# Second mixer of a two-layer decoder step: an earlier snapshot, a reordered last turn, and the row norm on silu(z)

**Trace summary.** The page is one execution under the profiler, slowest core; times in us unless marked ns, Lnnn a source line. Parts: engine busy times, 40 slices in busy tenths (PEclk is TensorE's granted clock), DMA queues, the critical chain, the costliest instruction groups (busy, mean ns, idle before and its releaser), DMA issues.

```text
span 882.6 us, 18897 instructions
## 1 busy us (share of the span) xinstructions
PE 847.2 (96%) x7049; PEld 830.7 (94%) x7049; DVE 717.7 (81%) x1245; ACT 546.6 (62%) x1123; POOL 188.6 (21%) x147
## 2 busy tenths in 40 slices
PE   5999999999999999999999999999999999999996
PEld 4999899999999999999999999999999999999996
DVE  4578899969997789998886888888888887764635
ACT  6567758554874477665755666666666666453334
POOL 5403540334133321560001111111111111000000
PEclk9989999999999999999999999999999999999998
DMA  7336627555465446734616666666666666333202
GB/s 175 100 102 198 185 80 234 152 147 148 142 200 161 111 118 195 220 101 119 171 49 141 147 144 144 144 145 148 155 159 158 153 154 151 120 109 101 76 1 97
DMA packets 170802, 122.60 MB, mean 139 GB/s; under 512 B 5864, under 2 KB 156016, under 8 KB 170144
## 3 DMA queue, kind: packets, MB, share of 16 engines
q1 hardware_dynamic: 123876, 76.15, 30.2%
q10 hardware_dynamic: 38756, 30.61, 11.5%
q0 software_dynamic: 8080, 14.64, 9.4%
HBM read 95.35 MB, written 12.14 MB: 122 GB/s over the span
## 4 chain that ended last, share of the span: by engine, by line
PE 50%; DVE 18%; issue 9%; ACT 6%; DMA 4%; DVEq 0%; ACTq 0%; SPq 0%
PE pair L2384 14%; PE pair L2452 9%; PE pair L2663 5%; PE pair L2725 5%; PE bank L2663 5%; PE bank L2725 4%; DMA raw<-in_sc_w_in 3%; ACT whi L1215 3%; DVE wlo L2049 3%; DVE acc L2078 2%; PE pair L2734 2%; DVE acc L1524 1%; PE bank L2384 1%; DVE zh L2244 1%; PE bank L2545 1%
## 5 line engine op out<-in xcount | busy, mean ns | idle before, releaser
L2384 PE MATMUL pair<-hhi,whi 128*128 128x260 f32 x656 | 135.5, 288 | 0.0
L2384 PE MATMUL pair<-hhi,wlo 128*128 128x260 f32 x656 | 132.7, 284 | 0.0
L2384 PE MATMUL pair<-hlo,whi 128*128 128x260 f32 x656 | 132.3, 283 | 0.0
L680 POOL DMA_DIRECT2D wlo<-raw x54 | 46.6, 865 | 304.9 <-ACT wlo L1217 304.8
L2384 PEld LDWEIGHTS pair<-hhi,whi 128*128 128x128 f32 x656 | 101.9, 190 | 2.5 <-DVE acc L1524 1.5
L2384 PEld LDWEIGHTS pair<-hlo,whi 128*128 128x128 f32 x656 | 101.9, 190 | 0.0
L2384 PEld LDWEIGHTS pair<-hhi,wlo 128*128 128x128 f32 x656 | 101.6, 190 | 0.0
L716 ACT ACTIVATE whi<-raw 128x1024 fp32r<-128x1024 f32 x60 | 63.2, 1053 | 42.7 <-DMA raw<-in_ssd_w_in 35.8
L1394 DVE TENSOR_TENSOR wlo<-raw,whi 128x1024 fp32r<-128x1024 f32 x56 | 69.1, 1242 | 1.5 <-ACT whi L716 0.8
L629 POOL TENSOR_TENSOR sample<-sample 128x1024 f32<-128x1024 f32 x16 | 48.9, 3056 | 90.0 <-DVE sample L1693 90.0
L1215 ACT ACTIVATE whi<-raw 128x512 fp32r<-128x512 f32 (+1 forms) x87 | 56.4, 649 | 13.1 <-PE pair L2734 7.5
(11 more groups left out here) (377 smaller groups left out, 2783.3 us busy)
## 6 DMA issues: line engine op xcount, KB each, us to landing
raw<-in_sc_w_in SPq DMA_DIRECT2D x64, 512.0 KB, 4.4
raw<-in_ssd_w_in SPq DMA_DIRECT2D x40, 512.0 KB, 4.1
wlo<-raw POOLq DMA_DIRECT2D x54, 256.0 KB, 4.8
abc<-a_rows ACTq DMA_DIRECT2D x16, 512.0 KB, 4.8
sample<-in_state_ssm ACTq DMA_DIRECT2D x16, 512.0 KB, 4.5
out_new_ssm_s<-sample ACTq DMA_DIRECT2D x16, 512.0 KB, 5.7
raw<-in_ssd_w_out SPq DMA_DIRECT2D x16, 512.0 KB, 4.3
raw<-in_sc_w_out SPq DMA_DIRECT2D x16, 512.0 KB, 3.7
```

Source lines behind the costliest of these rows:

```text
L680: pool.dma_start(form_half(wlo, item, 0).bitcast(F32), form_src(*item), accum_op=ALU.add).then_inc(low_in[item[1]], 16)
L2384: mm = pe.matmul(b, w[:, slot, k * P:(k + 1) * P], h[:, k, cols], start=(k == 0 and i == 0), stop=(k == KT - 1 and i == 2))
```

**Old kernel.**

| what | before |
|---|---|
| median of three runs | 885.65 us |
| the profiled execution, its own time | 885.54 us |
| its span in the trace | 882.6 us |
| granted TensorE clock, share of full speed | 0.993 |
| TensorE matmul busy | 847.2 us (96%) |
| VectorE busy | 717.7 us (81%) |
| ScalarE busy | 546.6 us (62%) |
| chain that ended last: TensorE, VectorE, ScalarE, DMA | 50%, 18%, 6%, 4% |

**Reference program.**

```python
def short_conv_mixer(h, buf, w_in, conv_w, w_out):
    proj = h @ w_in                      # 1024 -> 4 x 2048
    bg, cg, xin, z = (proj[..., i * D_SC:(i + 1) * D_SC] for i in range(4))
    conv, new_buf = causal_dwconv(cg * xin, buf, conv_w)   # 3 taps
    y = bg * conv * jax.nn.silu(z)
    return y @ w_out, new_buf

# in the layer loop
out_p, b_p = short_conv_mixer(rmsnorm(yp, norm_w[i]), zero_buf, ...)
yp = yp + out_p
...
y_prompt = rmsnorm(yp, final_norm_w)
```

**Change tried.** Four things are done. In each double turn ScalarE takes snapshot t ahead of rounding R3. The last turn begins like a double turn, with S1, A1, A2, S4 and S2, and multiplies z's whole chunk after them instead of first; forms, snapshots and VectorE's work around it follow that order. In every turn VectorE multiplies silu(z) by r1 before the convolution and the result by the convolution after it. The final residual adds the PSUM result to xT in two additions, where it was two products with r1 and one addition.

```diff
 def double_turn(j):                       # ScalarE
                 form_high(j, "Z2")
+                snapshot(j, "t")
                 form_high(j, "R3")
-                snapshot(j, "t")
                 form_high(j, "R4")
...
+                form_high(j + 1, "S4")
+                form_high(j + 1, "S2")
+                snapshot(j, "u2")
                 if is_double(j + 1):
...
                 else:
                     form_high(j + 1, "Z")
-                    form_high(j + 1, "S2")
-                    snapshot(j, "u2")
-                    form_high(j + 1, "S4")
                     silu_z1(j)
                     form_high(j + 1, "S3")
 def last_single():                        # ScalarE
                 first_tap1(j - 1)
+                snapshot(j, "y")
                 form_high(j, "G")
                 snapshot(j, "s")
-                silu_z1(j)
-                snapshot(j, "y")
                 form_high(j, "A22")
+                snapshot(j, "t")
                 out_high(0)
-                snapshot(j, "t")
                 for r in range(4):
                     y_high1(r)
+                silu_z1(j)
                 snapshot(j, "u")
 def residual(base, half, i):              # VectorE
-                scaled = zh[:, i % 2, :]
-                dve.tensor_tensor(scaled[:, 0:TH], bank[2 * i][:, 0:TH], r1[:, 0:TH], ALU.mult)
-                dve.tensor_tensor(scaled[:, TH:T], bank[2 * i + 1][:, 0:TH], r1[:, TH:T], ALU.mult).then_inc(scaled_done, 1)
-                dve.wait_ge(scaled_done, k + 1)
-                dve.tensor_tensor(xT[:, k, :], xT[:, k, :], scaled, ALU.add).then_inc(out_evac, 1)
+                dve.tensor_tensor(xT[:, k, 0:TH], xT[:, k, 0:TH], bank[2 * i][:, 0:TH], ALU.add)
+                dve.tensor_tensor(xT[:, k, TH:T], xT[:, k, TH:T], bank[2 * i + 1][:, 0:TH], ALU.add).then_inc(out_evac, 1)
 def conv1(j):                             # VectorE
+                dve.wait_ge(sl_done, j + 1)
+                dve.tensor_tensor(c2, th[:, :], r1, ALU.mult).then_inc(weighed_done, 1)
                 dve.wait_ge(tapa_done, j + 1)
...
-                dve.wait_ge(sl_done, j + 1)
-                dve.tensor_tensor(c2[:, 0:SEQ], th[:, 0:SEQ], cv[:, 0:SEQ], ALU.mult)
-                dve.tensor_tensor(c2[:, SEQ:T], th[:, SEQ:T], cv[:, DEC1:CONV1:TAPS1], ALU.mult).then_inc(c2_done, 1)
+                dve.wait_ge(weighed_done, j + 1)
+                dve.tensor_tensor(c2[:, 0:SEQ], c2[:, 0:SEQ], cv[:, 0:SEQ], ALU.mult)
+                dve.tensor_tensor(c2[:, SEQ:T], c2[:, SEQ:T], cv[:, DEC1:CONV1:TAPS1], ALU.mult).then_inc(c2_done, 1)
 def double_turn(j):                       # VectorE; form_low(j + 1, "Z") goes from before S2 to the end, S4 to its place in the other turns
-                    form_low(j + 1, "S4")
+                form_low(j + 1, "S4")
...
-                if not is_double(j + 1):
-                    form_low(j + 1, "Z")
                 form_low(j + 1, "S2")
...
                 if not is_double(j + 1):
-                    form_low(j + 1, "S4")
+                    form_low(j + 1, "Z")
 def last_turn(j):                         # TensorE, new; the waits are left out of this cut
+                product(j, "S1", 0, bank[5], ...)
+                product(j, "A1", 0, xbank(j), ...)
+                product(j, "A2", 0, bank[6], ...)
+                product(j, "S4", 0, bank[5], ...)
+                product(j, "S2", 0, xbank(j), ...)
+                pe.wait_ge(zr_done, j)
+                whole_chunk(j, "Z", 0)
+                product(j, "S3", 0, xbank(j), ...)
+                whole_chunk(j, "G", 2)
+                product(j, "A22", 0, xbank(j), ...)
```

More of the change, by code:

```diff
@@ L86 @@
 SINGLE_STEPS = ["Z", "P1", "P5", "P2", "P6", "P3", "P7", "G", "P4"]
+LAST_STEPS = ["P5", "P1", "P2", "P3", "P6", "Z", "P7", "G", "P4"]
 DOUBLE_STEPS = ["P5", "P1", "P2", "P3", "P6", "Q5", "P7", "Q1", "P4", "Q6", "Q2", "Q7", "Q3", "Q4"]
@@ L95, in numbered @@
     return {item: n + 1 for n, item in enumerate(item for part in lists for item in part)}
-STEP = numbered([(j, what) for what in (DOUBLE_STEPS if is_double(j) else SINGLE_STEPS)] for j in range(1, TILES))
-SNAP = numbered([(j, what) for what in (["y", "s", "t", "y2", "u", "s2", "t2", "u2"] if is_double(j) else ["s", "y", "t", "u"])]
+STEP = numbered([(j, what) for what in (DOUBLE_STEPS if is_double(j) else SINGLE_STEPS if j == 1 else LAST_STEPS)] for j in range(1, TILES))
+SNAP = numbered([(j, what) for what in (["y", "s", "t", "y2", "u", "s2", "t2", "u2"] if is_double(j) else ["s", "y", "t", "u"] if j == 1 else ["y", "s", "t", "u"])]
                 for j in range(1, TILES))
@@ L115, in forms_made @@
     return own + [(j + 1, f) for f in (["S1", "A1", "A2", "S4", "S2", "R1", "S3"] if is_double(j + 1) else
-                                       ["S1", "A1", "A2", "Z", "S2", "S4", "S3"])]
+                                       ["S1", "A1", "A2", "S4", "S2", "Z", "S3"])]
 def lows_made(j):
@@ L123, in lows_made @@
         return own
-    return own + [(j + 1, f) for f in (["S1", "S4", "S2", "R1"] if is_double(j + 1) else ["S1", "Z", "S2", "S4"])]
+    return own + [(j + 1, f) for f in (["S1", "S4", "S2", "R1"] if is_double(j + 1) else ["S1", "S4", "S2", "Z"])]
 ENTRY = [(1, f) for f in ("Z", "A", "S1", "S2", "S4", "S3")]
@@ L351, in hybrid_step @@
         zr_done, tapa_done = sem("zr_done"), sem("tapa_done")
-        pair2_done, neg_done, scaled_done = sem("pair2_done"), sem("neg_done"), sem("scaled_done")
+        pair2_done, neg_done, weighed_done = sem("pair2_done"), sem("neg_done"), sem("weighed_done")
         low_in = {f: sem(f"low_in_{f}") for f in ADDED_LOW}
@@ L2127, in corner22, with z_row @@
                 dve.tensor_tensor(xin2, snap_in["u"], snap_in["y"], ALU.add).then_inc(c22_done, 1)
-            def first_rows(j):
-                row, dec = row_of(j)
+            def z_row(j):
                 dve.wait_ge(step_done, STEP[j, "Z"])
@@ L2134, in first_rows @@
                 dve.tensor_tensor(zr[:, TH:T], bank[1][:, 0:TH], r1[:, TH:T], ALU.mult).then_inc(zr_done, 1)
-                form_low(j, "G")
-                form_low(j, "A22")
-                corner11(j)
             def last_rows(j):
@@ L2152, in first_single @@
             def first_single():
-                first_rows(1)
+                z_row(1)
+                form_low(1, "G")
+                form_low(1, "A22")
+                corner11(1)
                 corner12(1)
@@ L2172, in last_single @@
                 gate1(TURNS - 1)
-                first_rows(TURNS)
-                out_low(0)
+                form_low(TURNS, "G")
+                corner11(TURNS)
+                form_low(TURNS, "A22")
                 corner12(TURNS)
-                cache_row(TURNS)
-                corner22(TURNS)
                 for r in range(4):
                     y_low1(r)
+                out_low(0)
+                cache_row(TURNS)
+                z_row(TURNS)
+                corner22(TURNS)
                 out_low(1)
@@ L2740, in block_of, with first_turn @@
                 return buf[:, 4 * k:4 * k + 4, n * TH:(n + 1) * TH]
-            def single_turn(j):
-                first, second = ("A", "A") if j == 1 else ("A1", "A2")
+            def first_turn():
+                pe.wait_ge(zr_done, 1)
+                whole_chunk(1, "Z", 0)
+                pe.wait_ge(xin_free, 2)
+                product(1, "A", 0, xbank(1), block_of(hhi, 0, 0), block_of(hlo, 0, 0), True)
+                pe.wait_ge(mix_lo, 1)
+                product(1, "S1", 0, bank[5], fhi[:, 1, :, :], flo[:, 1, :, :], True)
+                pe.wait_ge(bg_free, 2)
+                product(1, "A", 1, bank[6], block_of(hhi, 1, 0), block_of(hlo, 1, 0), True)
+                pe.wait_ge(snap_done, SNAP[1, "s"])
+                pe.wait_ge(mix_lo, 2)
+                product(1, "S2", 0, xbank(1), fhi[:, 0, :, :], flo[:, 0, :, :], False)
+                pe.wait_ge(snap_done, SNAP[1, "y"])
+                product(1, "S4", 0, bank[5], block_of(hhi, 1, 1), block_of(hlo, 1, 1), False)
+                pe.wait_ge(snap_done, SNAP[1, "t"])
+                pe.wait_ge(mix_lo, 3)
+                product(1, "S3", 0, xbank(1), fhi[:, 2, :, :], flo[:, 2, :, :], False)
+                pe.wait_ge(cg_free, 2)
+                whole_chunk(1, "G", 2)
+                pe.wait_ge(snap_done, SNAP[1, "u"])
+                pe.wait_ge(mix_lo, 4)
+                product(1, "A22", 0, xbank(1), t4hi, t4lo, False)
@@ new lines, in last_turn @@
+            def last_turn(j):
+                pe.wait_ge(c12_done, j - 1)
+                product(j, "S1", 0, bank[5], fhi[:, 1, :, :], flo[:, 1, :, :], True)
+                pe.wait_ge(c21_done, j - 2)
+                product(j, "A1", 0, xbank(j), block_of(hhi, 0, 0), block_of(hlo, 0, 0), True)
+                pe.wait_ge(c11_done, j - 1)
+                product(j, "A2", 0, bank[6], block_of(hhi, 1, 0), block_of(hlo, 1, 0), True)
+                pe.wait_ge(snap_done, SNAP[j, "y"])
```

(12 more changed lines are left out.)

**Predicted.** It took VectorE's ordered work and the load it starts to bound the turns once t's wait was cut. The terms 3.7 - 2.1 - 1.5 - 1.8 = -1.7 us gave 884.0 us, range 876 to 890.

**After the run.** The kernel needs nearly the same time, 0.26% more.

The changed kernel takes 886.4 us (median of 20 runs, 882.75 to 888.91 us); the kernel before takes 883.4 us (20 runs, 882.35 to 886.3 us; the 885.65 us that the forecast started from was the median of three). The ratio is 1.0026, with a 95% interval of 1.0016 to 1.0036: slower by a quarter of a per cent, about 2.3 us (the two medians alone are 3.0 us apart). The forecast was 1.7 us less than before.

What follows compares the result with a forecast made beforehand.

Steps and rivals of the forecast that it cites:

- competition of two chains: In the double turns: cutting the old chain gains TensorE time, VectorE's chain takes it back; a turn about 0.3 us longer.
- TensorE's wait for snapshot t: In the turns: 13 waits, 10.2 us in all, cut by putting t first; TensorE alone would gain some 11 us.
- a second chain: VectorE's ordered work per turn, ending in 1.64 us idle for the load it starts; the product adds about 0.6 us.
- the double turns: Over 12 turns, each about 0.3 us longer rather than 0.9 us shorter: +3.7 us.
- TensorE's lead: TensorE can run ahead of VectorE by about 1.2 us, the margin estimated on snapshot y.
- the last wait for t: TensorE skips its final wait for snapshot t, 0.9 us; together with running ahead of VectorE, -2.1 us.
- the last turn: It no longer starts on z's late chunk, which cost 0.8 us and about as much again before it: -1.5 us.
- residual additions at the end: Final residuals on VectorE: two additions of about 0.42 us each keep TensorE's pace, -1.8 us.
- the old chain: In a turn, convolution, sum R3, snapshot t, then TensorE; estimated only 0.2 to 0.4 us longer than VectorE's own.

**Why the prediction was right in its mechanism and wrong in its sum.**

The main cause of the outcome: after the change VectorE's own round of work, not TensorE's wait, sets the length of a double turn, and the product silu(z) x r1 lengthens that round by 0.61 us. Beside its wait for the load of G, the round takes 19.88 to 19.91 us in every turn after the change, and 19.28 to 19.30 us without the product. The turns are 21.56 us apart after the change (21.11 us before). Without the product, with the old residuals and all else as changed, they are 21.00 us apart and the kernel takes 0.994 of the time before; with the product and the plain residuals alone, in the kernel before, they are 21.72 us apart and it takes 1.0063. With the same product moved one place ahead in VectorE's order, into 0.60 us of idle time, they are 21.06 us apart and it takes 0.9921. So the rest of the change gains about 0.6%, plain residuals with the product cost about 0.6%, and the two nearly cancel, with 0.26% left on the slower side.

The forecast had seen this competition of two chains, and its two sides were right. TensorE's wait for snapshot t would go, TensorE alone would gain 11 us, and a second chain, VectorE's work and the load that it starts itself, would take nearly all of it back. (It did not name the 0.60 us that VectorE waits for ScalarE inside that round.) Its sum had the wrong sign because two of its terms were mis-sized, the double turns and TensorE's lead. A third difference, at the very end, was in no term and isn't laid to the change. From the first turn on, the two traces give, beside the forecast's terms:

| term | forecast | measured |
|---|---|---|
| double turns, start of turn 2 to turn 13 | +3.7 us (about 0.3 us x 12) | +4.96 us (0.45 us x 11) |
| TensorE's lead, the last wait for t, the last turn | -2.1 - 1.5 = -3.6 us | -2.31 - 0.19 + 0.32 = -2.18 us |
| residual additions at the end | -1.8 us | -1.86 us |
| from the last sum of squares to the end of the span | none | +1.49 us |
| sum | -1.7 us | +2.41 us |

**The double turns.** The forecast took the old chain, through sum R3 and snapshot t to TensorE, to be 0.2 to 0.4 us longer than VectorE's own round, and the product to be 0.6 us. The product was right: alone, it makes the turn 0.61 us longer. The difference of the two chains was taken too large: with the wait for t cut and no product, the turn falls only from 21.11 to 21.00 us, by 0.11 us. (Without the one turn that a late load stretched it is 0.25 us, inside the forecast's range, so this size is uncertain.) In the changed kernel itself VectorE's round without the product comes to 19.29 + 1.66 = 20.95 us, with the mean wait for the load, 0.16 us under the spacing before. The forecast called its figure an estimate and gave no row for it. So a turn became 0.61 - 0.16 = 0.45 us longer, not 0.3 us: 0.15 us more, over 11 turns 1.7 us; the forecast's twelfth turn makes up some of it. The forecast's 0.9 us a turn for TensorE's wait was too much as well: before the change the wait for t was 0.70 to 0.71 us in twelve of the thirteen turns, and 1.73 us in the first.

The Trainium skill, in "VectorE: DVE Perf Modes", section "The TRN2 errata", gives (N + 151) / 0.96 ns for an fp32 sum of two tensors, measured there at 512 and 2048 columns. Taken over to this product of 520 columns, that is an estimate of 699 ns, and the trace's records of the product, 0.69 us, agree. What the turn pays is less, since the next instruction starts 0.61 us after it (585.19 to 585.80 us).

**TensorE's lead.** The forecast let TensorE run 1.2 us ahead, bounded by snapshot y, and skip its last wait for t. But the next snapshot in ScalarE's queue took over: TensorE waited for snapshot u in every turn from 2 to 14, for 0.5 to 0.95 us, 10.4 us in all. The wait had moved, not gone, and the last one, 0.95 us, is longer than the last wait for t was (0.71 us). The spacing from turn 13 to 14, where VectorE has no load to wait for, fell from 22.80 to 20.49 us (-2.31 us). From there to the first residual of the second half it is 110.66 us instead of 110.85 us, and from the start of the first turn to turn 2 it is 43.43 us instead of 43.11 us. In all this is 1.4 us short of the forecast. TensorE's two waits in the last turn, 0.57 and 0.77 us before, are gone, near the forecast's 1.5 us; so by estimate the lead and the last wait for t brought 2.18 - 1.34 = 0.84 us, where the forecast had 2.1 us.

**The end.** From the first residual of the second half to the last sum of squares it was 8.35 us and is 6.49 us: -1.86 us, as forecast. Two additions keep TensorE's pace, and ScalarE's squares end the chain instead.

**What wasn't in the sum.** From the last sum of squares to the end of the span, with transposes, scaling and stores, it was 11.10 us and is 12.59 us. The change doesn't touch these instructions, and in six profiled kernels this part lies between 10.94 and 13.45 us; the shortest has the plain residuals and the longest the old ones. So it is taken for scatter here, which one profile of each can't prove. Without that term the change makes +0.92 us between these two executions; the medians say 2.3 us, with an interval of about 1.4 to 3.2 us. Where the difference comes from, one profile of each can't settle. Nor is all of the gain from the moved product placed: the ratios 1.0026 and 0.9921 are 1.05% apart, some 9 us, and up to the closing part the traces show 7.1 us of it, 6.2 us between turns 2 and 14 (257.68 and 251.50 us) and 0.9 us ahead of turn 2.

The tempting reading was that moving snapshot t wins 10 us, because the list of waits shows 10.2 us of TensorE waiting for it. The Trainium skill, in "Perfetto Trace Analysis", section "Identifying the Most-Contended Engine", takes the engine with the highest occupancy for the one to improve first, and judges TensorE's headroom not by the busy time of its matmuls but by its use of the peak rate or the busy time of its weight loads. By the weight loads that engine is TensorE here: between 510 and 740 us they are busy 217.00 us of 230 after the change (the matmuls 221.19 us), and VectorE 202.52 us. Yet VectorE's round set the time, as the moved product shows. VectorE's idle time wasn't free: 1.7 us of it lies inside the round, behind a load that VectorE itself starts.

**What to carry to other kernels.**

When a wait on the busiest engine repeats in every turn, look for a second round of work that closes on itself before counting the wait as a gain: here VectorE's order, ending in a load that only starts when VectorE has freed the buffer, came to 21.00 us against a spacing of 21.11 us, and so the 0.7 us of waiting in a turn were worth 0.11 us (0.25 us without one late load). One way to find such a round: take the engine's wait for its load out of the spacing of the turns. What was left was the same to 0.03 us in every turn (19.88 to 19.91 us) where VectorE set the pace, and varied by 0.4 us (19.30 to 19.69 us) where it did not. Work added to the round cost its full start-to-start time here, 0.61 us, unless it was put into an idle slot that ends on something else: one place ahead, in front of a wait for ScalarE, the same instruction added nothing to it (19.28 to 19.30 us with it and without it). Moving snapshot t ahead in ScalarE's queue handed TensorE's wait to the next snapshot, u, and moving that too did harm: with snapshot u ahead as well, the time was 0.8% over the kernel before.

**What the runs showed of the hardware.**

The closing part, from the last sum of squares to the end of the span, differs by 2.5 us between profiled executions of nearly the same code (10.94 to 13.45 us), as much as the whole effect looked for. And the spacing of turns, which is even to 0.04 us where TensorE's wait for t paces the turn (21.09 to 21.13 us before, 21.71 to 21.74 us with the product alone), scatters where the wait for t is cut: 21.28 to 21.71 us after the change, 20.57 to 22.44 us without the product, and 20.68 to 22.19 us with the product in the idle slot. In these three kernels the scatter is that of VectorE's wait for the load, since the spacing without it is even to 0.03 us. VectorE's longest single wait for the load in these turns was 3.2 us without the product and 2.9 us with it in the idle slot, against 1.8 us in the kernels before and after the change; why a load comes late no run here shows.
